# Expert tokens by indirect DMA from DRAM, expert outputs added to DRAM rows, four weight pieces ahead

**Trace summary.** How to read it: one execution, slowest core, us unless ns; L and a number is a source line. 1 busy time by engine, 2 the same in 40 slices (tenths; PEclk the granted TensorE clock), 3 DMA queues, 4 the chain that set the end, 5 groups by cost and what they waited for, 6 DMA issues and landing times.

```text
span 1402.2 us, 21759 instructions
## 1 busy us (share of the span) xinstructions
PE 1374.4 (98%) x7543; PEld 1077.6 (77%) x7543; DVE 1123.7 (80%) x1229; ACT 922.1 (66%) x1067; POOL 21.4 (2%) x48
## 2 busy tenths in 40 slices
PE   8999999999989999999999999999999999999997
PEld 6999999999967767776777677677767767776775
DVE  3766664477589879888987988898899879879986
ACT  5545443343377767776776777777687777767775
POOL 2100000000000000000000000000000000000000
PEclk9999999999989999999999999999999999999999
DMA  8555555645478998999899899989989998998990
GB/s 273 182 183 179 178 182 208 199 157 186 151 254 323 368 376 321 364 367 365 321 366 376 320 362 376 362 322 364 373 320 367 375 361 316 366 382 318 356 361 30
DMA packets 205175, 417.44 MB, mean 298 GB/s; under 512 B 7556, under 2 KB 53700, under 8 KB 205140
## 3 DMA queue, kind: packets, MB, share of 16 engines
q1 hardware_dynamic: 204996, 416.44, 82.5%
q10 hardware_dynamic: 144, 0.52, 0.1%
HBM read 415.89 MB, written 1.05 MB: 297 GB/s over the span
## 4 chain that ended last, share of the span: by engine, by line
PE 95%; DVE 2%; ACT 1%; issue 1%; DMA 0%; ACTq 0%; SPq 0%; DVEq 0%
PE ps L1187 22%; PE ps L1188 22%; PE ps L1189 22%; PE ps L977 8%; PE ps L979 8%; PE ps L978 8%; PE ps L1221 1%; PE ps L1167 1%; DVE w_lo L680 1%; PE ps L1011 1%; PE ps L1178 1%; PE ps L1179 1%; ACT w_hi L488 1%; DMA tok<-x 0%; PE ps L1013 0%
## 5 line engine op out<-in xcount | busy, mean ns | idle before, releaser
L680 DVE TENSOR_TENSOR w_lo<-raw,w_hi 128x1024 fp32r<-128x1024 f32 x792 | 917.5, 1218 | 59.5 <-ACT w_hi L488 58.2
L488 ACT ACTIVATE w_hi<-raw 128x1024 fp32r<-128x1024 f32 x792 | 794.0, 1054 | 121.3 <-PE ps L1189 83.0
L1187 PE MATMUL ps<-w_hi,xg_hi 128*96 128x512 f32 x896 | 356.9, 398 | 7.3 <-DVE w_lo L680 6.0
L1189 PE MATMUL ps<-w_hi,xg_lo 128*96 128x512 f32 x896 | 353.1, 394 | 0.0
L1188 PE MATMUL ps<-w_lo,xg_hi 128*96 128x512 f32 x896 | 353.0, 394 | 0.0
L1187 PEld LDWEIGHTS ps<-w_hi,xg_hi 128*96 128x96 f32 x896 | 145.1, 162 | 69.3 <-DVE w_lo L680 9.1
L1189 PEld LDWEIGHTS ps<-w_hi,xg_lo 128*96 128x96 f32 x896 | 144.8, 162 | 63.2
L1188 PEld LDWEIGHTS ps<-w_lo,xg_hi 128*96 128x96 f32 x896 | 145.2, 162 | 59.1
L977 PE MATMUL ps<-n_hi,w_hi 128*128 128x258 f32 x656 | 188.0, 287 | 2.4 <-DVE n_lo L687 2.4
L978 PE MATMUL ps<-n_lo,w_hi 128*128 128x258 f32 x656 | 186.5, 284 | 0.0
L979 PE MATMUL ps<-n_hi,w_lo 128*128 128x258 f32 x656 | 186.3, 284 | 0.0
(11 more groups left out here) (171 smaller groups left out, 968.4 us busy)
## 6 DMA issues: line engine op xcount, KB each, us to landing
raw<-moe_w_gate SPq DMA_DIRECT2D x112, 1024.0 KB, 6.5
raw<-moe_w_up SPq DMA_DIRECT2D x112, 1024.0 KB, 7.3
raw<-moe_w_down SPq DMA_DIRECT2D x112, 1024.0 KB, 7.5
raw<-dense_w_gate SPq DMA_DIRECT2D x14, 1024.0 KB, 5.0
raw<-dense_w_up SPq DMA_DIRECT2D x14, 1024.0 KB, 4.9
raw<-dense_w_down SPq DMA_DIRECT2D x14, 1024.0 KB, 4.9
raw<-conv_w_in SPq DMA_DIRECT2D x12, 1024.0 KB, 5.1
raw<-conv_w_out SPq DMA_DIRECT2D x4, 1024.0 KB, 4.8
```

What stands on the lines that cost most here:

```text
L488: nc.scalar.activation(w_hi[:, q % RING, :], raw_sub(q), ACT.Copy).then_inc(hi_done, 1)
L680: nc.vector.tensor_tensor(w_lo[:, q % RING, :], raw_sub(q), w_hi[:, q % RING, :].bitcast(F32), ALU.subtract).then_inc(lo_done, 1)
L1187: mm(o, tok_hi, wh, start=first, stop=False)
L1189: return mm(o, tok_lo, wh, start=False, stop=last_one)
```

**Starting point.**

| | before |
|---|---|
| time, median of 3 | 1403.1 us (1402.36 to 1404.33) |
| profiled execution | 1403.92 us, span 1402.2 us |
| TensorE matmul busy | 1374.4 us (98%) |
| VectorE busy | 1123.7 us (80%) |
| ScalarE busy | 922.1 us (66%) |
| GpSimd busy | 21.4 us (2%) |
| mean DMA rate | 298 GB/s |

**Reference program.**

```python
def moe_swiglu(h, router, w_gate, w_up, w_down):
    logits = jnp.einsum('btd,de->bte', h, router).astype(jnp.float32)
    top_v, top_i = lax.top_k(logits, TOP_K)
    top_w = jax.nn.softmax(top_v, axis=-1)
    gates = jnp.sum(jax.nn.one_hot(top_i, N_EXPERTS, dtype=jnp.float32) * top_w[..., None], axis=-2)
    out = jnp.zeros_like(h)
    for e in range(N_EXPERTS):
        out = out + gates[..., e:e + 1] * swiglu(h, w_gate[e], w_up[e], w_down[e])
    return out
```

**Change tried.** The normed tokens `hn` and the residual are stored once to DRAM tensors. In every pass GpSimd then adds the 96 output rows of the pass before to rows of the residual's tensor by an indirect DMA, works out the next row numbers, and fetches the next tokens with a second indirect DMA; TensorE turns the fetched rows with eight transposes. Empty slots point at a spare row. Two one-hot matmuls (`slots_of`) give the row numbers and gates. Only the first pass gathers on TensorE, and only the last pass is combined there, in float32, after the sum has been read back from DRAM. `M_LEAD` goes from 2 to 4. Some routing work ahead of the first pass is rearranged, with a few matmuls added (`keep_busy`).

```diff
     LEAD = 4
-    M_LEAD = 2
...
         mT_lo = place("mT_lo", A_AL + 12288, [P, 4, CAP], F32R)
-        y_hi = place("y_hi", A_AH + 14336, [P, D], F32R)
-        y_lo = place("y_lo", A_AL + 14336, [P, D], F32R)
+        y_rows = place("y_rows", A_AH + 14336, [P, D], F32)
+        g_rows = place("g_rows", A_AL + 14336, [P, D], F32)
...
+        hn_dram = nc.dram_tensor("hn_dram", (SEQ, D), F32).ap()
+        sum_dram = nc.dram_tensor("sum_dram", (SEQ + P, D), F32).ap()
...
             return ps[:, bank:bank + 2, :].rearrange("p b (k t) -> p (b k) t", t=P)[:, :, 0:HALF]
+
+        def turned_in(b):
+            return ps[:, G_BANK[0] + b, 0:4 * CAP]
 
...
 
 
+            sp.wait_ge(scattered, 16 * n_pass)
+            sp.dma_start(racc[:, :, :], sum_dram[0:SEQ, :].rearrange("(a p) d -> p a d", p=P)).then_inc(sum_in, 16)
+
...
+            pool.wait_ge(hn_done, 2 * TT)
+            pool.dma_start(hn_dram.rearrange("(a p) d -> p a d", p=P), hn[:, :, :]).then_inc(hn_stored, 16)
+            pool.wait_ge(racc_done, 2 * TT)
+            pool.dma_start(sum_dram[0:SEQ, :].rearrange("(a p) d -> p a d", p=P), racc[:, :, :]).then_inc(sum_stored, 16)
+            pool.dma_start(sum_dram[SEQ:SEQ + P, :], y_rows[:, :]).then_inc(sum_stored, 16)
...
+            with pool.Fori(0, n_pass) as t:
+
+                def after(signal, value):
+                    pool.wait_ge(signal, value)
+                    pool.sem_inc(pool_went_on, 1)
+
+                after(y_done, 2 * t + 2)
+                pool.indirect_dma_start(sum_dram[:, :], bass.IndirectOffsetOnAxis(ap=put[0:CAP, 0:1], axis=0), y_rows[0:CAP, :],
+                                        None, compute_op=ALU.add).then_inc(scattered, 16)
+                after(scattered, 16 * t + 16)
+                after(slots_copied, t + 1)
+                pool.tensor_tensor(slot_work[:, 0:1], next_slots[:, 1:2], spare_row[:, :], ALU.mult).then_inc(pool_step, 1)
+                after(pool_step, 5 * t + 2)
+                pool.tensor_tensor(slot_work[:, 0:1], next_slots[:, 0:1], slot_work[:, 0:1], ALU.subtract).then_inc(pool_step, 1)
+                after(pool_step, 5 * t + 3)
+                pool.tensor_tensor(slot_work[:, 1:2], slot_work[:, 0:1], spare_row[:, :], ALU.add).then_inc(pool_step, 1)
+                after(pool_step, 5 * t + 4)
+                pool.tensor_copy(put[:, :], slot_work[:, 1:2]).then_inc(pool_step, 1)
+                pool.tensor_copy(slot_gate, next_slots[:, 2:3]).then_inc(slots_held, 1)
+                after(pool_step, 5 * t + 5)
+                after(slots_held, t + 1)
+                after(slots_copied, t + 2)
+                pool.tensor_copy(take[:, :], next_slots[:, 0:1]).then_inc(pool_step, 1)
+                after(pool_step, 5 * t + 6)
+                after(gath_ready, TT * t + TT)
+                pool.indirect_dma_start(g_rows[0:CAP, :], None, hn_dram[:, :],
+                                        bass.IndirectOffsetOnAxis(ap=take[0:CAP, 0:1], axis=0)).then_inc(rows_in, 16)
...
-            def y_high(t):
-
+            def turned(t):
+                for b in range(2):
+                    act.wait_ge(gath_ready, 2 * t + b + 1)
+                    nc.scalar.activation(xg_hi[:, 4 * b:4 * b + 4, :, :], turned_in(b), ACT.Copy).then_inc(xg_hi_done, 1)
+
+            def y_out(t):
                 act.wait_ge(sub_done, Q_MOE + PASS_S * (t + 1))
-                act.wait_ge(slot_gate_done, 1 + t + 1)
+                act.wait_ge(slots_held, t + 1)
+                act.wait_ge(scattered, 16 * t + 16)
                 for h in range(2):
-                    nc.scalar.activation(y_hi[0:CAP, 512 * h:512 * h + 512], ps[0:CAP, 4 + h, :], ACT.Copy,
-                                         scale=slot_gate[0:CAP]).then_inc(y_hi_done, 1)
+                    nc.scalar.activation(y_rows[0:CAP, 512 * h:512 * h + 512], ps[0:CAP, 4 + h, :], ACT.Copy,
+                                         scale=slot_gate[0:CAP]).then_inc(y_done, 1)
 
...
-                    if r == up_end(2) + 1 + BEHIND:
-                        act.wait_ge(pickT_ready, t + 1)
-                        nc.scalar.activation(pickT[0:CAP, :, :], ps[0:CAP, 3, 0:TT * P], ACT.Copy).then_inc(pickT_done, 1)
                     if r == PASS_S + 1:
-                        gathered(t + 1)
+                        turned(t + 1)
                     hi(Q_MOE + r, turns, t)
-                y_high(t)
+                y_out(t)
+
+            act.wait_ge(pickT_ready, 1)
+            nc.scalar.activation(pickT[0:CAP, :, :], ps[0:CAP, 3, 0:TT * P], ACT.Copy).then_inc(pickT_done, 1)
 
             nc.scalar.activation(warm[:, 1:2], eps, ACT.Sqrt)
             for tt in range(TT):
-                act.wait_ge(comb_added, TT * n_pass + tt + 1)
+                act.wait_ge(comb_added, 2 * tt + 2)
...
-            def y_low(t):
-                for h in range(2):
-                    at_ = slice(512 * h, 512 * h + 512)
-                    dve.wait_ge(y_hi_done, 2 * t + h + 1)
-                    nc.vector.scalar_tensor_tensor(out=y_lo[0:CAP, at_], in0=ps[0:CAP, 4 + h, :], scalar=slot_gate[0:CAP],
-                                                   in1=y_hi[0:CAP, at_].bitcast(F32), op0=ALU.mult,
-                                                   op1=ALU.subtract).then_inc(y_lo_done, 1)
-
-            def combined(t):
-                for h in range(2):
-                    at_ = slice(512 * h, 512 * h + 512)
-                    for tt in range(TT):
-                        dve.wait_ge(comb_ready, 2 * TT * t + TT * h + tt + 1)
-                        ins = nc.vector.tensor_tensor(racc[:, tt, at_], ps[:, (6, 2)[tt] + h, :], racc[:, tt, at_], ALU.add)
-                        if h == 1:
-                            ins.then_inc(comb_added, 1)
-
+            def turned(t):
+                for b in range(2):
+                    dve.wait_ge(xg_hi_done, 2 * t + b + 1)
+                    nc.vector.tensor_tensor(xg_lo[:, 4 * b:4 * b + 4, :, :], turned_in(b),
+                                            xg_hi[:, 4 * b:4 * b + 4, :, :].bitcast(F32), ALU.subtract).then_inc(xg_lo_done, 1)
+
+            def slots_out(t):
+                dve.wait_ge(slots_ready, t + 1)
+                nc.vector.tensor_copy(next_slots[0:CAP, :], ps[0:CAP, 3, 0:3]).then_inc(slots_copied, 1)
+
...
-                        combined(t)
+                        dve.wait_ge(slots_ready, t + 1)
+                        make_pick(t + 1).then_inc(pick_done, 1)
...
-                y_low(t)
-            combined(n_pass)
-
+
+            make_pick(n_pass - 1).then_inc(last_pick, 1)
+            dve.wait_ge(sum_in, 16)
+            for tt in range(TT):
+                for h in range(2):
+                    at_ = slice(512 * h, 512 * h + 512)
+                    dve.wait_ge(comb_ready, 2 * tt + h + 1)
+                    nc.vector.tensor_tensor(racc[:, tt, at_], ps[:, (6, 0)[tt] + h, :], racc[:, tt, at_],
+                                            ALU.add).then_inc(comb_added, 1)
...
-            for tt in range(TT):
-                mm(ps[:, 6, 32 + tt * E:32 + (tt + 1) * E], before[:, :], mask[:, tt, :], start=True, stop=True)
-            for tt in range(TT):
-                o = ps[:, 6, 64 + tt * E:64 + (tt + 1) * E]
-                mm(o, before[:, :], rest[:, tt, :], start=True, stop=False)
-                last = mm(o, ones[:, :], mask[:, tt, :], start=False, stop=True)
-            last.then_inc(pos_ready, 1)
-
-            for tt in range(TT):
-                last = mm(ps[:, 7, tt * E:(tt + 1) * E], ones[:, :], mask[:, tt, :], start=True, stop=True)
-            last.then_inc(count_ready, 1)
+            both, others = (v[:, :, :].rearrange("p a e -> p (a e)") for v in (mask, rest))
+            mm(ps[:, 6, 32:32 + TT * E], before[:, :], both, start=True, stop=True)
+            mm(ps[:, 6, 64:64 + TT * E], before[:, :], others, start=True, stop=False)
+            mm(ps[:, 6, 64:64 + TT * E], ones[:, :], both, start=False, stop=True).then_inc(pos_ready, 1)
+            pe.wait_ge(hn_done, 2)
+            mm(ps[:, 3, 0:TT * E], ones[:, :], both, start=True, stop=True).then_inc(count_ready, 1)
+
+            def keep_busy(n):
+
+                for _ in range(n):
+                    mm(ps[:, 2, 0:P], ones[:, :], before[:, :], start=True, stop=True)
+
+            keep_busy(3)
 
...
-            def combine(t):
-
-                pe.wait_ge(pickT_done, 1 + t)
-                for h in range(2):
-                    pe.wait_ge(y_lo_done, 2 * t + h + 1)
-                    for tt in range(TT):
-                        o = ps[:, (6, 2)[tt] + h, :]
-                        mm(o, pickT[0:CAP, tt, :], y_hi[0:CAP, 512 * h:512 * h + 512], start=True, stop=False)
-                        last = mm(o, pickT[0:CAP, tt, :], y_lo[0:CAP, 512 * h:512 * h + 512], start=False, stop=True)
-                        last.then_inc(comb_ready, 1)
+            def turn_rows():
+
+                for b in range(2):
+                    for k in range(4):
```

(169 more changed lines are left out.)

**Outcome.** New time over old: 0.984, so faster.

The changed kernel takes 1382.2 us (median of 4 runs, 1379.03 to 1383.22), the kernel before 1403.7 us beside it: a ratio of 0.984, with a 95% interval of 0.9816 to 0.9864. That is 21.5 us less; 27 were forecast, with a range that holds the result.

What follows compares the result with a forecast made beforehand. TensorE was taken to bound the passes: 4.2 us saved in each, about 33 us in eight, perhaps 2 at the entry, 1 or 2 lost in the tail; with doubt about transfers, about 27 us, giving 1376 us (1363 to 1396).

Steps and rivals of the forecast that it cites:

- TensorE bounds the passes: Expert passes: TensorE fills each 124.2 us pass, no wait for a transfer shows, so work removed from it counts once per pass.
- The hole closes with four pieces: Pass boundary: the 1.30 us hole, from the late weight split, should close, as four pieces are now ready.
- Eight transposes fewer save 0.85 us a pass: Gather in each pass: of sixteen transposes in 1.75 us eight remain, saving about 0.85 us.
- The work with `pick`: Each pass: its two transposes go, partly replaced by two tiny matmuls, saving an estimated 0.2 us.
- The tail loses 1 or 2 us: Kernel end: the tail of some 12 us may lose 1 or 2, as the last combination is in plain float32.
- The transfers hold part of the gain back: Weight stream in passes: if 365 GB/s is the ceiling, only 11 us are won; most of the gain expected, about 27 us.
- The fetch and the add lie off the path: GpSimd in each pass: some 70 us between choosing rows and their use, so both are expected off the path.
- The entry gives 2 us: Ahead of the first pass: less routing work may give 2 us.

**Why the prediction was right in the main and wrong in three terms.**

The main cause of the gain: TensorE sets the length of each expert pass, and it was relieved in two places. A pass went from 124.2 to 121.04 us. The larger part is the combination of the previous outputs, eight matmuls in 1.87 us: with eight matmuls of that size put back into every pass, a pass took 122.97 us and the kernel 1397.3 us, against 1382.2 for the changed one. The smaller part is a hole at the pass boundary: with four pieces ahead as the only change to the kernel before, a pass took 123.09 us and the kernel 1395.7 us, against 1403.4. Together the two runs give 15.1 + 7.7 = 22.8 us, and 21.5 were measured for the change. That the two sums lie so close is partly chance, as smaller gains elsewhere and a loss of some 4 us in the tail largely cancel.

- **TensorE bounds the passes: right.** The prediction took it from waits: none of TensorE's ended with a transfer. The eight matmuls put back cost 1.93 us a pass, their own 1.86 us and little else.
- **The hole closes with four pieces: right, its size a little high.** 1.30 us was read from the bracket behind the weight load; between the starts of the matmuls the gap was 1.24 us where 0.23 is the pitch, so 1.01 us could be won. With the four pieces as the only change the pass became 1.1 us shorter, and the wait was gone while VectorE still split the output for 1.40 us.
- **Eight transposes fewer save 0.85 us a pass: wrong.** They saved 0.26 us. The sixteen had stood in the time in which ScalarE and VectorE round and split the turned hidden block. With eight left, TensorE waits 0.59 us for the split; with five more put in, the wait fell to 0.18 us and the pass stayed at 121.04 us. The step that failed is counting work that covered a wait as work on the path. The work with `pick` was to save 0.2 us as well; its matmuls now take 0.62 us instead of 0.51. In all this makes 1.87 + 1.01 + 0.26 - 0.11 = 3.0 us a pass instead of 4.2; 3.16 were measured.
- **The tail loses 1 or 2 us: mis-sized, it loses 4.8 in the changed kernel's trace.** The four float32 matmuls of the last combination, eight records in the trace, took 6.51 us at a granted clock of 0.50 (1.2 GHz), after TensorE had waited 2.19 us for `pick` and 0.68 us for `pickT`; in the kernel before, the clock stood at 1.00 (2.4 GHz) from 1390 to 1396 us. With the operands in float32r the tail fell from 15.6 to 11.6 us, but there the clock was still at 1.00 when the combination began. In two runs with the changed kernel's tail, one with five more transposes in each pass and one with the fetch of rows done five times over, the clock fell only after the combination had begun: the same matmuls took 5.39 us and the tail 14.3 us. At 1.00 throughout, the eight records would take 3.4 us by the 0.43 us between two weight loads there, and the tail would lose 1.7 us, as an estimate from these rows. So the term that the forecast put at nothing is the clock, some 3 us of the 4.8, and how much of it falls on the combination differs from run to run. The Trainium skill, in "FP8 and Floating Point Precision", section "TensorE Precision Notes", counts four passes through the array for true float32. By that, as an estimate, 512 columns at 1.2 GHz take 1.71 us; the trace agrees, with weight loads 0.85 us apart and two to a matmul.
- **The transfers hold part of the gain back: wrong.** The prediction took 6 us off its sum of 33, as the DMA engines showed a share of 0.97 at 354 GB/s and 365 GB/s might be the ceiling. With the fetch done five times over, a pass still took 121.04 us, at a share of 1.04 and 380 GB/s. The 354 GB/s were no ceiling but the pace at which TensorE took the weights: 42 MiB in 124.2 us are 354.6 GB/s. The Trainium skill, in "Perfetto Trace Analysis", section "Identifying the Most-Contended Engine", calls occupancy misleading for the 16 DMA engines; the trace agrees, as 0.97 left room for at least 26 GB/s.
- **The fetch and the add lie off the path: right.** The add lands after 8.9 us and the fetch after 7.2 us (medians), GpSimd then waits up to 80.6 us for the next outputs, and TensorE never waits for rows.
- **The entry gives 2 us: not confirmed.** From the second layer's first transposes of tokens to the first pass's output the changed kernel took 133.7 us, against 139.05 before; in three runs with the changed kernel's entry (the fetch done five times over, five more transposes in a pass, the last combination in float32r) it was 135.3 us. About 3 us of the difference is the first pass's own saving, as in every pass, which leaves 0.7 to 2.3 us for the entry. No run has the rearranged routing work alone.

So the forecast of 1376 us was 6 us too low, and that it came so near is partly luck, as its errors partly cancel: savings in the gather and at the boundary read too large and a loss in the tail read too small, against a discount for transfers that was not due.

**What to carry to other kernels.**

Before counting a removed piece of work as a gain, look at what the other engines do meanwhile: what stood in their latency comes back as a wait, here 0.59 of the hoped-for 0.85 us. Where two engines feed a third in order, the number of pieces ready at a boundary has to outlast the longest detour of the feeders; four pieces did it, two didn't. Work moved to the end of a kernel is paid in full, and where TensorE has waited for other engines just before, it may run at half the clock: here at 0.50, where the combination that it replaced ran at 1.00.

**What the runs showed of the hardware that was not expected.**

- Weight transfers landed nearly twice as late without harm: with the fetch of rows done five times over it was 13.0 us instead of 7.0 for a piece of 1 MB, with ten raw buffers, and TensorE's pass stayed at 121.04 us.
- In every pass one tiny GpSimd operation takes about 5 us or more, and it is not always the same one. The three that work out row numbers, in two passes of the changed kernel:

```profile
767.17 0.42 POOL L527 TENSOR_TENSOR slot_work<-next_slots,spare_row 128x1 f32<-128x1 f32 x1 [7.80 <-DMA sum_dram<-y_rows,put]
767.77 4.95 POOL L529 TENSOR_TENSOR slot_work<-next_slots,slot_work 128x1 f32<-128x1 f32 x1 [0.18 <-POOL slot_work L527]
772.91 0.19 POOL L531 TENSOR_TENSOR slot_work<-slot_work,spare_row 128x1 f32<-128x1 f32 x1 [0.18 <-POOL slot_work L529]
...
888.54 5.25 POOL L527 TENSOR_TENSOR slot_work<-next_slots,spare_row 128x1 f32<-128x1 f32 x1 [8.13 <-DMA sum_dram<-y_rows,put]
893.96 0.19 POOL L529 TENSOR_TENSOR slot_work<-next_slots,slot_work 128x1 f32<-128x1 f32 x1 [0.18 <-POOL slot_work L527]
894.33 0.19 POOL L531 TENSOR_TENSOR slot_work<-slot_work,spare_row 128x1 f32<-128x1 f32 x1 [0.18 <-POOL slot_work L529]
```

All three work on 128x1 elements. In six of the eight passes the second is the long one, in two the first (7.61 us in the first pass); the others take 0.19 to 0.54 us. Means by line, 1945, 3764 and 190 ns, hide this. Why one of them is long stays open; spans on GpSimd are rough, and with its slack here it costs nothing.
